# The suffix-sum product of a stick-breaking attention stage as two fp32r matmuls, with the split on VectorE

**Profiler page.** The page is one execution under the profiler, slowest core; times in us unless marked ns, Lnnn a source line. Parts: engine busy times, 40 slices in busy tenths (PEclk is TensorE's granted clock), DMA queues, the critical chain, the costliest instruction groups (busy, mean ns, idle before and its releaser), DMA issues.

```text
span 3906.7 us, 35548 instructions
## 1 busy us (share of the span) xinstructions
PE 3187.8 (82%) x10072; PEld 1647.0 (42%) x10072; DVE 2319.0 (59%) x5461; ACT 1613.8 (41%) x4241; POOL 1649.1 (42%) x1176
## 2 busy tenths in 40 slices
PE   6798899869787888888888888787777777788777
PEld 5577544758666334333434443222222222223222
DVE  3343354252434666776766676676676667667664
ACT  2121487140322444554444444444444444444443
POOL 0000011000000455465544555666766666765675
PEclk8899899979988999999999999999999999999999
DMA  2101001121023999999999999999999999999998
GB/s 77 34 25 43 0 1 47 72 76 43 11 76 117 415 419 413 411 420 412 413 418 409 414 413 415 414 415 414 418 415 415 410 412 420 418 410 415 418 413 347
DMA packets 173010, 1147.66 MB, mean 294 GB/s; under 512 B 19472, under 2 KB 21536, under 8 KB 41632
## 3 DMA queue, kind: packets, MB, share of 16 engines
q0 software_dynamic: 147456, 1073.81, 66.8%
q1 hardware_dynamic: 25376, 71.87, 5.1%
HBM read 1141.41 MB, written 4.19 MB: 293 GB/s over the span
## 4 chain that ended last, share of the span: by engine, by line
DMA 29%; POOL 11%; PE 8%; issue 8%; ACT 7%; DVE 5%; POOLq 0%; DVEq 0%; ACTq 0%
DMA expert_rows<-in_uv,expert_index 29%; POOL expert_rows L1403 11%; PE expert_acc L1804 8%; DVE expert_rows L1609 4%; ACT L1705 1%; ACT expert_dg L1709 1%; ACT expert_wt L1706 1%; ACT L1643 1%; ACT expert_wt L1705 1%; ACT expert_w_hi L131 0%; DVE expert_w_lo L136 0%; ACT expert_best L1643 0%; DVE expert_hot L1493 0%; PE expert_side L142 0%; PE expert_side L143 0%
## 5 line engine op out<-in xcount | busy, mean ns | idle before, releaser
L1804 PE MATMUL expert_acc<-expert_rows,expert_dg 128*128 128x512 f32 x4096 | 2009.6, 621 | 509.0 <-ACT expert_dg L1709 507.8
L1403 POOL DMA_INDIRECT expert_rows<-in_uv,expert_index x1024 | 1599.4, 1562 | 1039.9 <-PE expert_acc L1804 725.4
L1609 DVE CUSTOM_DVE_ANT_0 expert_rows<-expert_rows,expert_xn 128x1024 f32<-128x1024 f32 x1024 | 1254.6, 1225 | 743.3 <-DMA expert_rows<-in_uv,expert_index 741.0
L1804 PEld LDWEIGHTS expert_acc<-expert_rows,expert_dg 128*128 128x128 f32 x4096 | 727.2, 192 | 1668.4 <-ACT expert_dg L1709 1088.5
L1705 ACT ACTIVATE expert_wt<-expert_dot 128x1 f32<-128x1 f32 x1024 | 207.6, 203 | 1369.3 <-DVE expert_dot L1609 1366.9
L1709 ACT ACTIVATE expert_dg<-ident,expert_wt 128x128 f32<-128x128 f32 x1024 | 411.2, 402 | 33.6
L1706 ACT ACTIVATE expert_wt<-expert_wt,expert_gate 128x1 f32<-128x1 f32 x1024 | 301.3, 294 | 33.3
L1395 POOL IOTA expert_iota<- 128x16 f32 x1 | 0.1, 144 | 575.3 <-PEq L1724 575.3
L905 POOL TENSOR_SCALAR_AFFINE_SELECT heads<-heads 128x128 f32<-128x128 f32 x64 | 20.7, 324 | 279.2 <-DVE heads L966 279.0
L966 DVE SCALAR_TENSOR_TENSOR heads<-stick_pz,stick_t 128x512 f32<-128x512 f32 (+3 forms) x96 | 53.5, 557 | 99.4 <-ACT stick_t L943 99.2
L142 PE MATMUL expert_side<-y_b_hi,expert_w_lo 128*128 128x512 f32 x128 | 103.8, 811 | 0.0
(11 more groups left out here) (357 smaller groups left out, 4170.7 us busy)
## 6 DMA issues: line engine op xcount, KB each, us to landing
expert_rows<-in_uv,expert_index POOLq DMA_INDIRECT x1024, 12.4
H<-in_x SPq DMA_DIRECT2D x8, 1024.0 KB, 10.1
pq_w_raw<-in_w_pq SPq DMA_DIRECT2D x16, 512.0 KB, 3.3
expert_w_raw<-in_w_pq SPq DMA_DIRECT2D x32, 256.0 KB, 9.3
stick_w_raw<-in_w_feat SPq DMA_DIRECT2D x8, 512.0 KB, 3.3
tok_w_raw<-in_w_tok SPq DMA_DIRECT2D x8, 512.0 KB, 4.2
out_w_raw<-in_w_out SPq DMA_DIRECT2D x8, 512.0 KB, 5.1
mk_w_raw<-in_w_mk SPq DMA_DIRECT2D x8, 512.0 KB, 5.2
```

The costliest lines, as they stand in the source:

```text
L1403: pool.indirect_dma_start(out=rows[R % ROWS], out_offset=None, in_=uv, in_offset=bass.IndirectOffsetOnAxis(ap=index[:, q, r:r + 1], axis=0 ...
L1609: nc.vector.tensor_tensor_reduce(rows[R % ROWS][:, 0:D], rows[R % ROWS][:, 0:D], xn[:, :], 1.0, 0.0, ALU.mult, ALU.add, dot[:, h % 2, r:r ...
L1804: last_mm = nc.tensor.matmul(acc[:, h * HALF:(h + 1) * HALF], dg[:, r % DG, :], rows[(TOPK * (PH * b + g) + r) % ROWS][:, D + h * HALF:D + ...
```

**Timings so far.**

| What | us |
|---|---|
| Median of 3 runs | 3908.86 (3908.38 to 3912.85) |
| The profiled execution, its own time | 3908.38 |
| Its span in the trace | 3906.7 |
| TensorE matmul busy | 3187.8 (82%) |
| VectorE busy | 2319.0 (59%) |
| ScalarE busy | 1613.8 (41%) |
| GpSimd busy | 1649.1 (42%) |

**Computes.**

```python
def _stick_breaking(q, k, v):
    # A[t,s] = sigmoid(z_ts) * prod_{s<j<t} (1 - sigmoid(z_tj)), z = q.k/sqrt(d)
    ...
    for i in range(S_ // Q_BLOCK):
        start, end = i * Q_BLOCK, (i + 1) * Q_BLOCK
        z = jnp.einsum('bhtd,bhsd->bhts', qh[:, :, start:end], kh[:, :, :end])
        mask = jnp.arange(end)[None, :] < jnp.arange(start, end)[:, None]
        log_1m = jnp.where(mask, jax.nn.log_sigmoid(-z), 0.0)
        suffix = lax.cumsum(log_1m, axis=3, reverse=True) - log_1m
        a = jnp.where(mask, jnp.exp(jax.nn.log_sigmoid(z) + suffix), 0.0)
        outs.append(jnp.einsum('bhts,bhsd->bhtd', a, vh[:, :, :end]))
```

**Modification.** The softplus tile is split by VectorE into two fp32r tiles: a copy (high) and the difference (low). The triangular matrix is copied to fp32r once, by ScalarE. The product of the triangle with the softplus tile becomes two matmuls of fp32r operands, low and high, in place of one in fp32; the product of the carry with the full matrix stays fp32. Order is changed as well: the first two rounds of a pair of heads trade places, GpSimd masks a round's softplus tiles ahead of the older exponentials, VectorE does the split ahead of the carries, and the split of finished outputs moves from the head of VectorE's step to its end.

```diff
--- before.py
+++ after.py
@@ -861,6 +861,7 @@
         sem(n) for n in ("z_full", "logs", "sp_ready", "sp_masked", "carry_ready", "r_full", "a_ready",
                          "a_masked", "pv_done", "o_free"))
     q_ready, act_done, hi_ready = sem("q_ready"), sem("act_done"), sem("hi_ready")
+    sp_hi_ready, split, tri_ready = sem("sp_hi_ready"), sem("split"), sem("tri_ready")
     NH = SEQ // HALF
     QB = HALF // P
     S = 6
@@ -868,7 +869,7 @@
 
 
 
-    rounds = [(-1, 0, 1), (0, 1, 7), (0, 1, 6), (-1, 0, 0), (0, 1, 5), (0, 1, 4), (0, 0, 3), (0, 1, 3), (0, 0, 2),
+    rounds = [(0, 1, 7), (-1, 0, 1), (0, 1, 6), (-1, 0, 0), (0, 1, 5), (0, 1, 4), (0, 0, 3), (0, 1, 3), (0, 0, 2),
               (0, 1, 2), (0, 1, 1), (0, 1, 0)]
     work = [(pr + d, th, j, max(0, j - QB * th) * P) for pr in range(PAIRS + 1) for d, th, j in rounds
             if 0 <= pr + d < PAIRS and (pr < PAIRS or d)]
@@ -891,6 +892,9 @@
         t = co.sb("stick_t", [P, S, HALF], ctx=cx)
         sps, aw = spare[:, 0:S, :], tok[:, T_OG - 1, 0:S, :]
         v = tok[:, T_VS - 1, :, :]
+        sp_hi = co.sb("stick_sp_hi", [P, S, HALF], F32R, ctx=cx)
+        sp_lo = co.sb("stick_sp_lo", [P, S, HALF], F32R, ctx=cx)
+        tri = co.sb("stick_tri", [P, P], F32R, ctx=cx)
         carry = co.sb("stick_carry", [P, 2, NH, 2, HALF], ctx=cx)
         pz = [cx.enter_context(nc.psum_tensor(f"stick_pz{j}", [P, HALF], F32)) for j in range(S)]
         po = [cx.enter_context(nc.psum_tensor(f"stick_po{j}", [P, HALF], F32)) for j in range(NH)]
@@ -906,19 +910,20 @@
                                    base=0, pattern=[[1, P]], channel_multiplier=-1).then_inc(done, 1)
 
             for i in range(M + 2):
+                for m in (2 * i, 2 * i + 1):
+                    if i < M and diag[m]:
+                        pool.wait_ge(sp_ready, m + 1)
+                        strict(sps[:, m % S, :], tile(m)[3], sp_masked)
                 for n in (2 * i - 4, 2 * i - 3):
                     if n >= 0 and diag[n]:
                         pool.wait_ge(a_ready, n + 1)
                         strict(aw[:, n % S, :], tile(n)[3], a_masked)
-                for m in (2 * i, 2 * i + 1):
-                    if i < M and diag[m]:
-                        pool.wait_ge(sp_ready, m + 1)
-                        strict(sps[:, m % S, :], tile(m)[3], sp_masked)
 
         @block.scalar
         def _(act):
             link = Chain(act, act_done)
             act.preload_act_table_set(LN_EXP)
+            nc.scalar.activation(tri[:, :], negtri[:, :], ACT.Copy).then_inc(tri_ready, 1)
 
             def queries(pr):
                 nc.scalar.activation(feat[:, pr, :], feat[:, pr, :], ACT.Copy, scale=SB_DH ** -0.5).then_inc(q_ready, 1)
@@ -948,6 +953,42 @@
         def _(dve):
 
             for i in range(M + 5):
+                two = (2 * i, 2 * i + 1) if i < M else ()
+                for m in two:
+                    c0, s = tile(m)[3], m % S
+                    if m >= S:
+                        dve.wait_ge(carry_ready, upto(adds, m - S))
+                        dve.wait_ge(split, m - S + 1)
+                    dve.wait_ge(logs, m + 1)
+
+                    nc.vector.scalar_tensor_tensor(sps[:, s, c0:], pz[s][:, c0:], 0.0, t[:, s, c0:],
+                                                   ALU.max, ALU.add).then_inc(sp_ready, 1)
+                for m in two:
+                    c0, s = tile(m)[3], m % S
+                    if m >= S:
+                        dve.wait_ge(r_full, m - S + 1)
+                    if diag[m]:
+                        dve.wait_ge(sp_masked, upto(diag, m))
+                    else:
+                        dve.wait_ge(sp_ready, m + 1)
+                    nc.vector.tensor_copy(sp_hi[:, s, c0:], sps[:, s, c0:]).then_inc(sp_hi_ready, 1)
+                    dve.wait_ge(sp_hi_ready, m + 1)
+                    low(nc, sp_lo[:, s, c0:], sps[:, s, c0:], sp_hi[:, s, c0:]).then_inc(split, 1)
+                for m in two:
+                    _, th, j, c0 = tile(m)
+                    h, s = m % 2, m % S
+                    if j > 0:
+
+                        k = QB * th + QB - 1 - j
+                        new, old = carry[:, h, th, k % 2, :], carry[:, h, th, (k + 1) % 2, :]
+                        if before[m] is not None:
+                            dve.wait_ge(r_full, before[m] + 1)
+                        c1 = c0 + P if diag[m] else c0
+                        if c1 < HALF:
+                            dve.wait_ge(carry_ready, upto(adds, before[m]))
+                            nc.vector.tensor_tensor(new[:, c1:], old[:, c1:], sps[:, s, c1:], ALU.add).then_inc(carry_ready, 1)
+                        if diag[m]:
+                            nc.vector.tensor_copy(new[:, c0:c1], sps[:, s, c0:c1]).then_inc(carry_ready, 1)
                 n = 2 * (i - 4) + 1
                 if 0 <= n < N and tile(n)[2] == 0:
                     pr, th, _, _ = tile(n)
@@ -956,50 +997,22 @@
                     nc.vector.tensor_copy(hi, po[th][:, :]).then_inc(hi_ready, 1)
                     dve.wait_ge(hi_ready, ended.index((pr, th)) + 1)
                     low(nc, lo, po[th][:, :], hi).then_inc(o_free, 1)
-                two = (2 * i, 2 * i + 1) if i < M else ()
-                for m in two:
-                    c0, s = tile(m)[3], m % S
-                    if m >= S:
-                        dve.wait_ge(carry_ready, upto(adds, m - S))
-                    dve.wait_ge(logs, m + 1)
-
-                    nc.vector.scalar_tensor_tensor(sps[:, s, c0:], pz[s][:, c0:], 0.0, t[:, s, c0:],
-                                                   ALU.max, ALU.add).then_inc(sp_ready, 1)
-                for m in two:
-                    _, th, j, c0 = tile(m)
-                    h, s = m % 2, m % S
-                    if j > 0:
-
-                        k = QB * th + QB - 1 - j
-                        new, old = carry[:, h, th, k % 2, :], carry[:, h, th, (k + 1) % 2, :]
-                        if before[m] is not None:
-                            dve.wait_ge(r_full, before[m] + 1)
-                        c1 = c0 + P if diag[m] else c0
-                        if diag[m]:
-                            dve.wait_ge(sp_masked, upto(diag, m))
-                        else:
-                            dve.wait_ge(sp_ready, m + 1)
-                        if c1 < HALF:
-                            dve.wait_ge(carry_ready, upto(adds, before[m]))
-                            nc.vector.tensor_tensor(new[:, c1:], old[:, c1:], sps[:, s, c1:], ALU.add).then_inc(carry_ready, 1)
-                        if diag[m]:
-                            nc.vector.tensor_copy(new[:, c0:c1], sps[:, s, c0:c1]).then_inc(carry_ready, 1)
 
         @block.tensor
         def _(pe):
+            pe.wait_ge(tri_ready, 1)
             for i in range(M + 3):
                 if 0 <= i - 2 < M:
                     _, th, j, c0 = work[i - 2]
                     for h in range(2):
                         n = 2 * (i - 2) + h
                         s = n % S
-                        if diag[n]:
-                            pe.wait_ge(sp_masked, upto(diag, n))
-                        else:
-                            pe.wait_ge(sp_ready, n + 1)
+                        pe.wait_ge(split, n + 1)
                         k = QB * th + QB - 1 - j
                         c1 = c0 + P if diag[n] else c0
-                        last = nc.tensor.matmul(pz[s][:, c0:], negtri[:, :], sps[:, s, c0:], start=False,
+                        nc.tensor.matmul(pz[s][:, c0:], tri[:, :], sp_lo[:, s, c0:], start=False, stop=False,
+                                         skip_group_check=True)
+                        last = nc.tensor.matmul(pz[s][:, c0:], tri[:, :], sp_hi[:, s, c0:], start=False,
                                                 stop=(c1 == HALF), skip_group_check=True)
                         if c1 < HALF:
                             pe.wait_ge(carry_ready, upto(adds, before[n]))
```

More of the change, by code:

```diff
@@ L950, in _ @@
             for i in range(M + 5):
[L951 to L958, removed]
                 two = (2 * i, 2 * i + 1) if i < M else ()
@@ L986, in _ @@
                             nc.vector.tensor_copy(new[:, c0:c1], sps[:, s, c0:c1]).then_inc(carry_ready, 1)
+                n = 2 * (i - 4) + 1
+                if 0 <= n < N and tile(n)[2] == 0:
+                    pr, th, _, _ = tile(n)
+                    dve.wait_ge(pv_done, n + 1)
+                    hi, lo = (x[:, GLA_HEADS + pr, th * HALF:(th + 1) * HALF] for x in mix_t)
+                    nc.vector.tensor_copy(hi, po[th][:, :]).then_inc(hi_ready, 1)
+                    dve.wait_ge(hi_ready, ended.index((pr, th)) + 1)
+                    low(nc, lo, po[th][:, :], hi).then_inc(o_free, 1)
         @block.tensor
         def _(pe):
+            pe.wait_ge(tri_ready, 1)
             for i in range(M + 3):
```

**Forecast.** TensorE sets the stage's pace, ScalarE close behind; TensorE's 28 us gain is mostly eaten as VectorE reaches 181 to 200 us, so the stage goes from 204.5 to about 200 us, other stages unchanged: 3904 us, range 3886 to 3921.

**Effect.** New time over old: 1.0158, so slower.

The kernel became slower: 3970.58 us against 3908.62 us (medians of four runs each), a ratio of 1.0158 with a 95% interval of 1.0140 to 1.0176, or 62 us more. The profiled execution after spans 3970.4 us.

What follows compares the result with a forecast made beforehand.

Steps and rivals of the forecast that it cites:

- faster: Whole kernel: the sign given the highest chance, 0.38, against 0.34 for within 0.2% and 0.28 for slower.
- TensorE's saving: Attention stage: two fp32r matmuls per triangle product, 0.39 us less per full tile, 28 us in all, TensorE at about 174.
- the loop from logarithm to the next exponential: Attention stage: the split lies in this loop, which runs through the matmul; some 2 us more per full pair of tiles.
- some 2 us more per full pair: Attention stage: what the split adds to the loop for each full pair of tiles, after the mask too.
- VectorE's work: Attention stage: subtractions about 53 us, copies 34 to 53, overlap gives back about 8; VectorE goes from 102.5 to 181 to 200.
- The other side: Attention stage: copy at one element a cycle, VectorE stalls on masks and own copies; stage about 217 us, kernel 3921; slower 0.28.

**Why the prediction was wrong.**

The prediction was 3904 us, 3886 to 3921, with faster the likeliest; it measured 3970.58 us, slower by 62.

**The main cause.** The change turned a stage that TensorE filled into one in which TensorE waits at hand-overs, for 70 of 269.7 us, and it did so in two ways. First, it put the split between softplus and triangle product, inside a loop that goes around the engines: with the fp32r split, but the rounds, GpSimd's masks and VectorE's output split in their old order, the kernel took 3938.4 us, 31 us more than before. Second, its reorderings made the product with v wait: put alone into the kernel before, they cost 45.5 us (3952.58 us). Together they cost 62 rather than 77. One reason is on record: a wait taken away at one place partly returns at the next. With only GpSimd's masks put back in the changed kernel, the waits for the mask fell by 14.8 us and those for the low half rose by 8.9.

**The step that failed: TensorE's saving was booked as time, the split's latency was only mentioned.** The prediction let TensorE, ScalarE and VectorE overlap almost fully, at 174 to 200 us of work each, and the stage end at about 200. It named the loop from logarithm to the next exponential and "some 2 us more per full pair", but its sum has no term for it. The term was larger than the 28 us of TensorE's saving. With VectorE making both halves and TensorE still multiplying the plain fp32 tile, the kernel took 3914.51 us when TensorE did not wait for the halves and 3950.41 us when it did: 35.9 us for the wait, 0.75 us in each of 48 rounds, and 5.8 us for the work itself. The prediction's 2 us for each full pair would have come to twice the 35.9 us (36,864 columns are 36 full pairs, 72 us); why half of it was hidden, no run shows.

Here is how that loop reads on the timeline (start us, us, instruction), in the kernel with the split but the old orders:

```profile
581.56 1.28 DVE L972 SCALAR_TENSOR_TENSOR heads<-stick_pz,stick_t 128x512 f32<-128x512 f32 x2
...
582.75 0.42 DVE L982 CAST stick_sp_hi<-heads 128x512 fp32r<-128x512 f32 x1
...
583.20 0.69 DVE L136 TENSOR_TENSOR stick_sp_lo<-heads,stick_sp_hi 128x512 fp32r<-128x512 f32 x1
...
583.95 0.50 PE L1013 MATMUL stick_pz<-stick_sp_lo,stick_tri 128*128 128x512 f32 x1 [1.82 <-DVE stick_sp_lo L136]
...
584.36 0.69 DVE L136 TENSOR_TENSOR stick_sp_lo<-heads,stick_sp_hi 128x512 fp32r<-128x512 f32 x1
...
587.45 1.70 PE L1030 MATMUL stick_pz<-H 64*128 64x512 f32 x4
```

Softplus of both tiles is done at 582.84 (581.56 + 1.28), but the first product starts at 583.95, after TensorE idled 1.82 us; the second tile's low half is done at 585.05; and z of the round after next (L1030), which TensorE takes behind both tiles' products, starts at 587.45. Only with that z can ScalarE begin its logarithms. Moving z ahead of those products, with nothing else changed, took 3919.21 us, 19 us less, and the wait for the low half fell from 40.8 to 7.5 us. So the loop runs largely through z; z then waited 18.8 us in all for the exponentials that free its slots.

**The step left out: the order.** The prediction put the reorderings at nothing, without a reason. In the changed kernel, the last tile of a pair of heads and the first of the next use the same PSUM bank with no round between them, so VectorE has to empty the bank at once. But VectorE does that at the end of its step, behind the softplus and the split of a round whose z was just issued. One of the three borders between pairs of heads, in the timeline of the changed kernel:

```profile
594.01 1.13 PE L1030 MATMUL stick_pz<-H 64*128 64x512 f32 x4
...
597.22 0.69 DVE L964 SCALAR_TENSOR_TENSOR heads<-stick_pz,stick_t 128x512 f32<-128x512 f32 x1 [0.24 <-ACT stick_t L948]
...
599.03 0.69 DVE L964 SCALAR_TENSOR_TENSOR heads<-stick_pz,stick_t 128x512 f32<-128x512 f32 x1 [1.11 <-ACT stick_t L948]
...
600.09 0.69 DVE L136 TENSOR_TENSOR stick_sp_lo<-heads,stick_sp_hi 128x512 fp32r<-128x512 f32 x1
600.16 1.20 POOL L909 TENSOR_SCALAR_AFFINE_SELECT tok<-tok 128x128 f32<-128x128 f32 x2
600.70 0.51 DVE L974 CAST stick_sp_hi<-heads 128x512 fp32r<-128x512 f32 x1
601.24 0.69 DVE L136 TENSOR_TENSOR stick_sp_lo<-heads,stick_sp_hi 128x512 fp32r<-128x512 f32 x1
601.85 0.68 DVE L997 CAST x_t_hi<-stick_po 128x512 fp32r<-128x512 f32 x1
602.57 0.69 DVE L136 TENSOR_TENSOR x_t_lo<-stick_po,x_t_hi 128x512 fp32r<-128x512 f32 x1
603.32 0.69 PE L1045 MATMUL stick_po<-tok 128*64 128x128 f32 x4 [8.18 <-DVE x_t_lo L136]
```

TensorE stood 8.18 us for `x_t_lo`, the low half of the finished output. Most of that is not the split: VectorE first had to wait for ScalarE's logarithms of both tiles (softplus at 597.22 and 599.03 us). With the reorderings and no split, the three waits are still up to 5.9 us each.

Stepwise, with the fp32r split in all: old orders 3938.4 us; new order of rounds 3950.0; new rounds and masks 3948.7; all three 3970.6. Old rounds with the other two new took 3950.6. So the order of rounds costs 11.6 us with the others old and 20.0 with the others new; the late output split costs 22 on top of new rounds and masks; and the new masks show no cost until the output split is late: with both others new, old masks save 7.8 us. A single price for each reordering doesn't exist, as their waits overlap.

**TensorE's saving: right per tile, mis-sized as time.** The forecast said 0.39 us less for a full triangle product. In the kernel with the split and the old orders, the carry products of two full tiles start at 569.01 and 570.34 us, 1.33 us apart; before, at 600.54 and 602.26, 1.72 apart: 0.39 less. The first two lines are that kernel's, the last is from before:

```profile
569.01 1.02 PE L1019 MATMUL stick_pz<-stick_carry,negone 128*128 128x512 f32 x2
...
570.34 1.02 PE L1019 MATMUL stick_pz<-stick_carry,negone 128*128 128x512 f32 x2
...
600.54 1.02 PE L1006 MATMUL stick_pz<-stick_carry,negone 128*128 128x512 f32 x2
```

But of the 28 us that this sums to, the kernel got 12.0: with the halves made and waited for, 3950.41 us with the fp32 product, 3938.4 with the fp32r products (from two groups of runs, in which the kernel before differed by under 2 us). Between these two, TensorE's busy time in the stage fell by 23.2 us (214.1 to 190.9), and its idle time rose by 8.5 (35.0 to 43.5). In the whole change the busy time came to 199.5 us and not to the 174 forecast; the clock, below, bears on that.

**VectorE's work: nearly right.** 181 to 200 us were forecast, with two elements a cycle for the copy as the favourable case; it was busy 176.8 us, a little under the low end, with a full copy at 437 ns and a full subtraction at 692. The Trainium skill, VectorE: DVE Perf Modes, section The perf-mode tier table, has fp32 copies in SBUF at 2× and `tensor_tensor` at 1×; by that rule the trace agrees, 437 against 692 ns for the same 512 columns, here with an fp32r output. That was about VectorE's best case, and the stage still lost 65 us.

**The clock.** The prediction had no term for TensorE's clock. The granted clock of the stage went from 0.98 to 0.86. Up to the wait of 8.18 us above, from 590 to 595.14 us, it was 1.00. Over the wait itself it averaged 0.81, and over the matmuls behind it, from 603.32 to 605 us, it was 0.50, the 1.2 GHz level. From 608 to 610 us, with TensorE busy throughout, it was 1.00 again. After another wait, of 2.48 us, the granted clock was 0.50 too, and the product with v of two 512-column tiles took 1.97 us where it takes 1.08 at the full 2.4 GHz:

```profile
617.94 1.97 PE L1045 MATMUL stick_po<-tok 128*64 128x512 f32 x4 [2.48 <-POOL tok L909]
```

The Trainium skill, TensorE: Matmul & The Clock Gate, Part 1, says that the slow clock is the default state and activity releases it; the trace fits, with the fall to 0.50 over a wait and the return to 1.00 under work.

So a waiting TensorE paid twice, once idle and once with longer matmuls. With the reorderings alone, whose matmuls are those of the kernel before, its busy time grew from 202.4 to 219.9 us (granted clock 0.89), 17.5 of the 48.5 us that the stage grew; the other 31.0 were idle. In the same way, 12.2 of the 39.8 us that waiting for the halves added to the stage were longer matmuls (201.9 to 214.1 us busy, with the fp32 product in both kernels). For the whole change an estimate is the difference between the 199.5 us measured and the 174 forecast, about 25 us. It is no clean price: no run changed the clock alone, and a faster TensorE might only have waited longer.

**The range.** Its upper end, 3921 us, rested on a slower copy and some stalls on VectorE. The other side was put as VectorE running out of throughput; it came as latency, with VectorE idle for a third of the stage (176.8 of 269.7 us busy).

**What to carry to other kernels.**

When engines pass tiles round in a fixed order, and one of them is about full, price a change twice: by busy time, and by the loop (follow one tile from z to the instruction that lets the next z start, and add what the change puts on it). Here 73 us more of VectorE's work cost 5.8 us beside the loop and 41.7 us inside it. And take each reordering in a diff as a change of its own: look for the last reader of a buffer and its next writer, and what stands between them in each engine's order.

**What the runs showed of the hardware beyond that.**

GpSimd's mask of a 128x128 block took longer with VectorE's split beside it. Masks of the exponentials took 323 ns on average before and 436 ns in the changed kernel: two in a row at 600.16 us took 1.20 us, with VectorE's copy and subtraction running beside them (see the border between pairs of heads above), where a single one takes 0.29 at the shortest. With VectorE's split made but not waited for, in the old orders, they took 416 ns; with the new orders and no split, 327. So it comes with VectorE's work and not with the order. The first line is from the split made but not waited for, the second from the reorderings alone:

```profile
L909 POOL TENSOR_SCALAR_AFFINE_SELECT tok<-tok 128x128 f32<-128x128 f32 x64 | 25.6, 416 | 31.1 <-ACT tok L939 31.0
...
L905 POOL TENSOR_SCALAR_AFFINE_SELECT tok<-tok 128x128 f32<-128x128 f32 x64 | 19.8, 327 | 38.7 <-ACT tok L934 38.7
```

By what way VectorE slows the mask, no run took apart.
